# Rounding the gated block on ScalarE instead of VectorE in the expert layer's V pass

**Profiler page.** How to read it: one execution, slowest core, us unless ns; L and a number is a source line. 1 busy time by engine, 2 the same in 40 slices (tenths; PEclk the granted TensorE clock), 3 DMA queues, 4 the chain that set the end, 5 groups by cost and what they waited for, 6 DMA issues and landing times. The chain is left out here.

```text
span 3977.3 us, 70448 instructions
## 1 busy us (share of the span) xinstructions
PE 3754.5 (94%) x25721; PEld 3538.5 (89%) x25721; DVE 2510.9 (63%) x4772; ACT 1094.8 (28%) x1445; POOL 1513.3 (38%) x1121
## 2 busy tenths in 40 slices
PE   8878879999999999999998977999999999999997
PEld 8764679999999998999988567999999999899997
DVE  3643357787752247788785946788764225888887
ACT  2311233233332221222213334223333222222222
POOL 0001000078888435344420000018888825444440
PEclk9889889999999999999998988999999999999999
DMA  7245423355676569999974212335576557999994
GB/s 264 72 169 216 150 80 106 112 136 128 172 173 146 160 183 261 255 267 267 259 189 175 101 52 97 106 118 137 129 186 162 139 174 202 260 273 261 263 269 128
DMA packets 346182, 695.41 MB, mean 175 GB/s; under 512 B 116993, under 2 KB 176514, under 8 KB 345666
## 3 DMA queue, kind: packets, MB, share of 16 engines
q1 hardware_dynamic: 221890, 563.33, 45.1%
q0 software_dynamic: 124160, 130.48, 16.7%
HBM read 559.66 MB, written 133.40 MB: 174 GB/s over the span
## 5 line engine op out<-in xcount | busy, mean ns | idle before, releaser
L1710 POOL DMA_INDIRECT summed_gates<-experts_gate_s,experts_at_gate x512 | 905.2, 1768 | 1014.1 <-DVE experts_at_gate L2134 843.8
L1772 PE MATMUL ps<-peer_x_then_r_xh,experts_ul 128*128 128x260 f32 x4096 | 1164.0, 284 | 0.0
L1773 PE MATMUL ps<-experts_over_x_xl,experts_uh 128*128 128x260 f32 x4096 | 1156.4, 282 | 0.0
L1774 PE MATMUL ps<-peer_x_then_r_xh,experts_uh 128*128 128x260 f32 x4096 | 1156.1, 282 | 0.0
L1973 DVE TENSOR_TENSOR experts_ul<-experts_u,experts_uh 128x1024 fp32r<-128x1024 f32 x512 | 628.2, 1227 | 756.2 <-ACT experts_uh L1872 753.9
L1872 ACT ACTIVATE experts_uh<-experts_u 128x1024 fp32r<-128x1024 f32 x512 | 540.4, 1056 | 969.3 <-DMA experts_u<-peer_v 764.6
L1772 PEld LDWEIGHTS ps<-peer_x_then_r_xh,experts_ul 128*128 128x128 f32 x4096 | 771.9, 188 | 0.0
L1773 PEld LDWEIGHTS ps<-experts_over_x_xl,experts_uh 128*128 128x128 f32 x4096 | 771.1, 188 | 0.0
L1774 PEld LDWEIGHTS ps<-peer_x_then_r_xh,experts_uh 128*128 128x128 f32 x4096 | 769.7, 188 | 0.0
L1837 PE MATMUL ps<-experts_over_a_ah,experts_ul 128*128 128x448 f32 x2048 | 743.8, 363 | 22.9 <-DVE experts_over_a_al L2202 22.8
L1838 PE MATMUL ps<-experts_over_a_al,experts_uh 128*128 128x448 f32 x2048 | 743.1, 363 | 0.0
(11 more groups left out here) (381 smaller groups left out, 4693.7 us busy)
## 6 DMA issues: line engine op xcount, KB each, us to landing
experts_u<-peer_u SPq DMA_DIRECT2D x256, 512.0 KB
experts_u<-peer_v SPq DMA_DIRECT2D x256, 512.0 KB
hidden<-experts_act SPq DMA_DIRECT2D x256, 260.0 KB, 2.1
experts_act<-hidden SPq DMA_DIRECT2D x256, 224.0 KB, 7.7
experts_over_b_g<-summed_gates SPq DMA_DIRECT2D x64, 512.0 KB, 6.7
gates<-experts_over_b_g SPq DMA_DIRECT2D x48, 512.0 KB, 3.4
experts_over_b_g<-gates SPq DMA_DIRECT2D x64, 384.0 KB, 10.5
mla_ct<-cache POOLq DMA_DIRECT2D x64, 320.0 KB, 7.1
```

The source lines that it names most:

```text
L1710: pool.indirect_dma_start(out=summed_gates.rearrange("(n o) -> n o", o=1), out_offset=bass.IndirectOffsetOnAxis(ap=at_gate[:, t, n:n + 1], ...
L1772: pe.matmul(o, ul[:, b % 4, c], xh[:, c, h, 0:TH], start=(c == 0), stop=False)
L1773: pe.matmul(o, uh[:, b % 4, c], xl[:, c, h, 0:TH], start=False, stop=False)
L1774: mm = pe.matmul(o, uh[:, b % 4, c], xh[:, c, h, 0:TH], start=False, stop=(c == KC - 1))
```

**Old kernel.**

| what | value |
|---|---|
| time, median of 3 runs | 3983.74 us |
| profiled execution: its own time, its span | 3978.92 us, 3977.3 us |
| TensorE busy over the span | 94% |
| VectorE, ScalarE, GpSimd busy over the span | 63%, 28%, 38% |
| 3700 to 3800 us (V pass of the second layer): first matmuls of a chunk | 167 |
| the same stretch: granted clock, DMA busy share, GB/s | 1.00, 0.96, 266 |
| 1700 to 1800 us (V pass of the first layer): DMA busy share, GB/s | 0.95, 266 |
| 3350 to 3930 us: ScalarE's V split waiting for its transfer | 368.7 us, 94 times, longest 11.5 us |
| the same stretch: ScalarE's V split waiting for TensorE | 87.6 us, 25 times |
| the same stretch: VectorE's V remainder waiting for ScalarE | 50.9 us, 48 times |

**Reference program.**

```python
def peer_ffn(x, w_q, sub_keys, u_tab, v_tab):
    ...
        idx = jnp.take_along_axis(cand_idx.reshape(...), top_pos, axis=-1)
        g = jax.nn.softmax(top_s, axis=-1)
        u = u_tab[idx]
        v = v_tab[idx]
        act = jax.nn.gelu(jnp.einsum('thkd,td->thk', u, xb).astype(jnp.float32), approximate=False)
        return jnp.einsum('thk,thkd->td', (g * act).astype(xb.dtype), v)
```

**Modification.** ScalarE gets the rounding of `gated` to `ah`, after its split of the V rows of each block; VectorE keeps the subtraction, and the product for the next block moves from the end of VectorE's block to right behind that subtraction.

```diff
@@ scalar engine
+                def round_block(m, b):
+
+                    act_e.wait_ge(block_done, NK + m - 1)
+                    act_e.wait_ge(gated_ready, m + 1)
+                    act_e.activation(ah[:, b % 2, 0:TD], gated[:, 0:TD], ACT.Copy).then_inc(a_high, 1)
+
+                round_block(0, 0)
                 for m in range(4):
                     high(NK + m + LOW, m + LOW)
+                    round_block(m + 1, m + 1)
                 with act_e.Fori(1, NK // 4 - 1) as i:
                     for b in range(4):
                         high(NK + 4 * i + b + LOW, b + LOW)
+                        round_block(4 * i + b + 1, b + 1)
                 high(2 * NK - 1, 3)
+                for m in range(NK - 3, NK):
+                    round_block(m, m)
@@ vector engine
                 def split(m, b):
                     v.wait_ge(block_done, NK + m - 1)
-                    wait(v, gated_ready, m + 1)
-                    v.tensor_copy(ah[:, b % 2, 0:TD], gated[:, 0:TD]).then_inc(a_high, 1)
                     wait(v, a_high, m + 1)
                     v.tensor_tensor(al[:, b % 2, 0:TD], gated[:, 0:TD], ah[:, b % 2, 0:TD].bitcast(F32), ALU.subtract
                                     ).then_inc(a_ready, 1)
@@ pair(i)
                             split(m, b)
+                            if not isinstance(m, int) or m + 1 < NK:
+                                product(m + 1, (b + 1) % GB, (GB * par + b + 1) // GB % 2)
                             if not isinstance(m, int) or 0 < m < NK + 1 - LOW:
                                 low(NK + m + LOW - 1, b + LOW - 1)
                             if not isinstance(m, int) or m >= LAG:
                                 add_pick(m - LAG, (GB * par + b - LAG) % 16)
-                            if not isinstance(m, int) or m + 1 < NK:
-                                product(m + 1, (b + 1) % GB, (GB * par + b + 1) // GB % 2)
```

**Effect.** New time over old: 1.0075, so slower.

The changed kernel took 4011.03 us (median; 4007.6 to 4017.05, four runs) against 3983.43 us before: a ratio of 1.0075, 95% interval 1.0061 to 1.0089, so 27.6 us slower. (The ratio is estimated from the single runs; the quotient of the two medians is 1.0069.) The profiled execution has a span of 4006.0 us, 28.7 us more than before.

What follows compares the result with a forecast made beforehand. The prediction took TensorE to set the pace in the V pass, at 4.80 us a block. It added 256 x 0.25 = 64 us of loss to the old time and forecast 4045 us, range 3970 to 4115.

Steps and rivals of the forecast that it cites:

- The rounding behind the split would stall TensorE: V pass: rounding queued on ScalarE behind a split waiting for its transfer delays TensorE's next block, some 3 us in the stretch shown.
- harmless so far: V pass, old kernel: ScalarE's split waited 764.6 us for V rows over the run, costing nothing because two blocks lay ahead.
- The buffer loop would get longer, and cost time by itself: V buffers: loop 4.05 instead of 2.29 us, leaving transfers about 5.5 us; one took 12.8, shortening only if blocks slow.
- 0.25 us a block, 64 us in all: V pass: loss taken for each of 256 blocks, 256 x 0.25 = 64 us over the run.
- A small ceiling for a gain (22.8 us, 0.6%): V pass: TensorE's first product of a chunk waited 22.8 us for VectorE's low part, the most a gain could recover.
- The way to the other side: V pass: transfers land within tolerance with VectorE less crowded, most of 22.8 us returns, 3966 us; chance of faster 0.14.

**Why the prediction had the direction and the queue right, and the size wrong.**

The main cause of the loss: ScalarE works its queue in order, and the change put the rounding of a block behind the split of V rows that are needed only two blocks later and whose transfer is often late. So TensorE's next block waits for a transfer that it does not need yet. In the changed kernel 56 block starts were late, by 44.1 us in sum, and each followed a rounding that stood directly behind a split that had waited for its transfer; in the kernel before 25 were late, by 26.6 us. With the rounding put ahead of the split, and nothing else changed, the kernel took 3980.5 us instead of 4011.0, as fast as before the change (ratio 0.9996, interval 0.9986 to 1.0006). The Trainium skill, page "TensorE: Matmul & The Clock Gate", section "Architectural detail: the array is 16× 32×32, not 1× 128×128", calls ScalarE and VectorE strict first-in-first-out engines; the trace agrees, with a rounding whose input was complete at 3913.63 us and which started at 3917.75, behind the split.

- **The rounding behind the split would stall TensorE.** Right. The forecast of some 3 us for one stall holds for the largest only: the two largest were 3.62 and 3.07 us, and the mean of the 56 was 44.1 / 56 = 0.79 us.
- **The split's wait for its transfer was "harmless so far".** Wrong. In the kernel before, VectorE's low V rows wait for the same split and stand ahead of the product for the next block in VectorE's queue. At 23 of that kernel's 25 late block starts VectorE had waited there, 22.2 us of lateness in sum; the late transfer from which the forecast worked out its stall of 3 us cost the kernel before 1.79 us already. The change moved the product ahead of the low V rows, which ends this path, and opened the one through ScalarE. So it is 44.1 less 26.6, 17.5 us, that the block starts lost.
- **The buffer loop would get longer, and cost time by itself.** The length was right: from the start of a split to the issue of the next load into its buffer the median went from 2.6 to 4.5 us (forecast 2.29 to 4.05 us, without the delays between operations). The cost was wrong. The forecast put a transfer of 12.8 us, one slow case, against 5.5 us of room and argued that transfers shorten only if the blocks slow down. The traces hold the signals by which a transfer reports its landing, and they show that the transfers themselves shortened: from issue to landing the median V load took 6.4 us before and 4.8 us in the changed kernel, and a landed load then waited a median of 0.1 us for its split in both. The blocks need not slow down for it: with the product alone moved the median was 4.6 us and the V passes took 1.7 us less than before. Nor does the loss follow the length of the loop: with the rounding alone moved it was 3.6 us and the V passes lost 18.1 us; with the product alone moved it was 4.0 us and the kernel lost nothing (3977.6 us, ratio 0.9989).
- **0.25 us a block, 64 us in all.** This is the step that failed: the term was mis-sized, and it was assumed, not worked out from the stall, on the two premises above, the harmless wait and the transfers that cannot shorten. The V passes lost 21.6 us, 21.6 / 256 = 0.084 us a block. The rest of the measured 27.6 us is mostly a term that was missing: 2.26 instead of 0.12 us at each turn from the U to the V pass, 4.3 us for two layers, since the first rounding now waits behind the gelu of the last U block. The two give 25.9 us. (3983.74 + 64 is 4047.7; the forecast of 4045 does not say where the other 3 us went.)
- **A small ceiling for a gain (22.8 us, 0.6%).** The right order, though this one wait does not hold all of it: the late block starts of the kernel before come to 26.6 us. The best form measured, with the rounding ahead of the split, won 7.9 us in the V passes and gave 4.3 us back at the turns; its whole time does not differ from the kernel before beyond the interval.
- **The way to the other side** was that the transfers would land in time once VectorE is less crowded. VectorE lost 99 us of busy time (2510.9 to 2411.7 us), but what had held TensorE up was the order of VectorE's queue and not its load, and the splits still waited 767 us for V rows.
- **The product's early place** was not priced by itself. Alone it changes the time little, as it trades one wait for another: VectorE then waits 162.6 us for hidden values (17 late block starts, 23.8 us), and no longer holds the product behind the low V rows; with only the rounding moved, the kernel still took 4011.8 us (ratio 1.0057, interval 1.0037 to 1.0078).

**What to carry to other kernels.**

Before an operation moves to an engine with idle time, look at what that engine waits for and what will stand ahead of the operation in its queue: here an engine 28% busy was idle because it waited for transfers, and an operation that the next block needs had to wait with it. In an in-order queue put work for the next block ahead of prefetching work for later blocks, and check the first and the last turn of a loop separately, where the neighbour in the queue is another one. Follow a wait through every queue in the old order too before calling it harmless: here the same late transfers already reached TensorE through VectorE's queue, and only the difference was the cost of the change. And the time that a transfer took under load is not what it needs: here the loads landed sooner when they were issued later, so price a longer loop by the wait that reaches the pacing engine.

**What was not expected of the hardware.**

The DMA engines were 96% busy at 3700 to 3800 us before, and 91% in the changed kernel (255 against 266 GB/s). With the rounding ahead of the split they were 92% busy at 272 GB/s: more bytes than before in less busy time, so a busy share near 1 did not mean that no byte more could be moved.

The V loads, of 512 KB each, landed sooner after their issue when they were issued later in the loop: a median of 6.4 us before, 4.8 us in the changed kernel and 4.6 us with the product alone moved, where the V passes were no longer than before (1259.4 against 1261.1 us). Why was not tested.
